# At most four row gathers under way on GpSimd in a decoder block with expert retrieval

**Profiler page.** The page is one execution under the profiler, slowest core; times in us unless marked ns, Lnnn a source line. Parts: engine busy times, 40 slices in busy tenths (PEclk is TensorE's granted clock), DMA queues, the critical chain, the costliest instruction groups (busy, mean ns, idle before and its releaser), DMA issues.

```text
span 1003.1 us, 8411 instructions
## 1 busy us (share of the span) xinstructions
PE 795.6 (79%) x2726; PEld 460.2 (46%) x2726; DVE 603.0 (60%) x1359; ACT 192.6 (19%) x483; POOL 492.6 (49%) x529
## 2 busy tenths in 40 slices
PE   5999999999595779768595969775876958595684
PEld 5867588867352435334252524342433524252231
DVE  6345674236786575846557484744775574775646
ACT  1112222201312121213032112212130321212111
POOL 1000000000767566766666666666666666667562
PEclk8799999999797889898897988896878978797797
DMA  9999956572999999999999999999999999999895
GB/s 348 368 374 338 341 192 247 190 253 85 353 363 384 321 377 371 381 352 370 360 360 362 369 374 369 380 361 371 332 376 348 372 363 361 377 353 413 295 375 219
DMA packets 112282, 338.48 MB, mean 337 GB/s; under 512 B 9184, under 2 KB 20976, under 8 KB 112112
## 3 DMA queue, kind: packets, MB, share of 16 engines
q0 software_dynamic: 73728, 268.47, 70.8%
q1 hardware_dynamic: 35936, 67.11, 18.7%
q10 hardware_dynamic: 2576, 2.37, 0.8%
HBM read 336.87 MB, written 1.05 MB: 337 GB/s over the span
## 4 chain that ended last, share of the span: by engine, by line
PE 38%; POOL 19%; issue 13%; DVE 11%; another core or an unknown queue 10%; DMA 7%; ACT 1%; SPq 0%; DVEq 0%; POOLq 0%; ACTq 0%
POOL ring L351 19%; PE bank L1159 16%; PE bank L987 10%; DVE ring L832 5%; DMA ring<-in_peer_u_dram,small 3%; PE bank L1090 3%; PE bank L980 3%; DMA ring<-in_peer_v_dram,small 2%; PE bank L1123 2%; DMA ring<-in_w_cond_dram 1%; PE bank L1104 1%; DVE ln L609 1%; PE h_ps L953 1%; ACT h_sb L519 1%
## 5 line engine op out<-in xcount | busy, mean ns | idle before, releaser
L832 DVE CUSTOM_DVE_ANT_0 ring<-ring,h_ps 128x1024 f32<-128x1024 f32 x256 | 309.6, 1221 | 198.7 <-DMA ring<-in_peer_u_dram,small 179.6
L351 POOL DMA_INDIRECT ring<-in_peer_u_dram,small x256 | 247.1, 965 | 291.3 <-DVE small L813 202.7
L1159 PE MATMUL bank<-ring,small 128*128 128x512 f32 x512 | 257.9, 668 | 143.6 <-issue 82.4
L351 POOL DMA_INDIRECT ring<-in_peer_v_dram,small x256 | 241.6, 944 | 159.2 <-issue 67.7
L1159 PE MATMUL bank<-ring,h_sb 128*128 128x512 f32 x500 | 232.0, 624 | 28.1 <-ACT h_sb L519 20.1
L1159 PEld LDWEIGHTS bank<-ring,small 128*128 128x128 f32 x512 | 109.1, 217 | 282.9 <-issue 282.9
L1159 PEld LDWEIGHTS bank<-ring,h_sb 128*128 128x128 f32 x500 | 99.4, 202 | 151.1 <-issue 150.6
L987 PE MATMUL bank<-hT,ring 128*128 128x256 f32 x448 | 101.4, 386 | 1.1 <-ACT hT L402 1.1
L987 PEld LDWEIGHTS bank<-hT,ring 128*128 128x128 f32 x448 | 85.7, 193 | 16.0 <-issue 4.4
L1123 PE MATMUL bank<-hT,wpq 128*128 128x128 f32 x512 | 64.2, 280 | 10.0 <-issue 9.6
L1123 PEld LDWEIGHTS bank<-hT,wpq 128*128 128x128 f32 x512 | 62.4, 195 | 18.7 <-issue 18.0
(11 more groups left out here) (159 smaller groups left out, 508.1 us busy)
## 6 DMA issues: line engine op xcount, KB each, us to landing
ring<-in_w_cond_dram SPq DMA_DIRECT2D x10, 2048.0 KB, 13.9
ring<-in_w_in_dram SPq DMA_DIRECT2D x8, 2048.0 KB, 12.8
wpq<-in_w_peer_q_dram SPq DMA_DIRECT2D x8, 1024.0 KB, 12.0
ring<-in_w_cond_dram SPq DMA_DIRECT2D x4, 1024.0 KB, 14.5
ring<-in_w_out_dram SPq DMA_DIRECT2D x2, 2048.0 KB, 10.8
ring<-in_peer_u_dram,small POOLq DMA_INDIRECT x256
ring<-in_peer_v_dram,small POOLq DMA_INDIRECT x256
ring<-in_w_in_dram SPq DMA_DIRECT2D x2, 1024.0 KB, 15.7
```

The costliest lines, as they stand in the source:

```text
L351: nc.gpsimd.indirect_dma_start(out=dst[e], out_offset=None, in_=table[0], in_offset=bass.IndirectOffsetOnAxis(ap=idx[:, k:k + 1], axis=0)) ...
L832: V.tensor_tensor_reduce(u_ring[e], u_ring[e], h_ps[:], 1.0, 0.0, ALU.mult, ALU.add, acol[:, g, e:e + 1]).then_inc(dots_done, 1)
L1159: last = T.matmul(bank[ACC_BANKS[t][m]][:], diag_of(p, g)[:, e, :], v_ring[e][:, m * BLK:(m + 1) * BLK], start=False, stop=end, skip_group ...
```

**Timings so far.**

| | before |
|---|---|
| median of 3 runs | 1006.95 us (999.93 to 1008.94) |
| the profiled execution, its own time | 1004.91 us |
| the profiled execution, its span | 1003.1 us |
| TensorE busy | 795.6 us (79%) |
| VectorE busy | 603.0 us (60%) |
| GpSimd busy | 492.6 us (49%) |
| ScalarE busy | 192.6 us (19%) |
| GpSimd's gather queue, share of the DMA engines | 70.8%, 268.47 MB |
| all DMA over the span | 338.48 MB, mean 337 GB/s |

**Computes.**

```python
def _peer(h, w_peer_q, peer_sub_keys, peer_u, peer_v):
    ...
    expert_idx = jnp.take_along_axis(cand_idx, best_pos, axis=-1)
    g = jax.nn.softmax(best_s, axis=-1).astype(h.dtype)
    ...
    def one(args):                       # 128 tokens, 128 experts each
        hb, ib, gb = args
        u = peer_u[ib]
        a = jax.nn.gelu(jnp.einsum('td,ted->te', hb, u), approximate=False)
        return jnp.einsum('te,ted->td', gb * a, peer_v[ib])
```

**Change tried.** Ahead of a gather GpSimd now waits until the gather issued four before it has landed, on the semaphore of that gather's own slot. For the first four u gathers of a group these are the last four v gathers of the group before, for the first four v gathers the last four u gathers of the same group. The very first four gathers have none ahead of them.

```diff
--- before.py
+++ after.py
@@ -64,6 +64,7 @@
 GT1, SH2, SC2, GT2 = range(4)
 LN_G, LN_B = 0, 1
 UROW, VROW, ROWS = 4, 12, 16
+IN_FLIGHT = 4
 
 
 
@@ -352,6 +353,11 @@
                         out=dst[e], out_offset=None, in_=table[0],
                         in_offset=bass.IndirectOffsetOnAxis(ap=idx[:, k:k + 1], axis=0)).then_inc(landed[e], 16)
 
+                def row_landed(m):
+
+                    n, kind, e = m // (2 * GROUP), m // GROUP % 2, m % GROUP
+                    pool.wait_ge(v_in[e] if kind else u_in[e], 16 * (n + 1))
+
                 pool.wait_ge(idx_ready, p + 1)
                 for g in range(2):
                     n = 2 * p + g
@@ -359,10 +365,13 @@
 
                     pool.wait_ge(dots_done, GROUP * n + GROUP)
                     for e in range(GROUP):
+                        if 2 * GROUP * n + e >= IN_FLIGHT:
+                            row_landed(2 * GROUP * n + e - IN_FLIGHT)
                         gather(peer_u, u_ring, e, first + e, u_in)
                     for e in range(GROUP):
                         if e % 2 == 0:
                             pool.wait_ge(v_used, GROUP * n + e + 2)
+                        row_landed(2 * GROUP * n + GROUP + e - IN_FLIGHT)
                         gather(peer_v, v_ring, e, first + e, v_in)
 
             for i in range(0, PAIRS // 2):
```

**After the run.** Change in run time: +8.0%.

With the waits the kernel takes 1086.84 us (median of 10 runs, 1079.25 to 1090.37), against 1006.05 us of the kernel before in the same comparison (10 runs). The ratio is 1.0798, 95% interval 1.0759 to 1.0837: 81 us slower, outside the predicted range of 990 to 1050 us. The profiled execution took a span of 1086.7 us, against 1003.1.

The account below looks back on a forecast made before the run. The prediction took the stream of 512 gathers to be bound by the DMA transfers. It summed 1006.95 + 20 (508 gathers slowed by the cap) - 2 (sooner end) to about 1025 us, range 990 to 1050.

Parts of the forecast that it names:

- direction and path: Whole gather stream: the change removes nothing, adds 508 waits on GpSimd; about 20 us slower, all on the path.
- the way of a row: Start of the gather stream: the fourth row, three ahead of it, takes 5.92 us from issue to use.
- the division by four: Gather stream with four rows under way: one row can pass every 5.92 / 4 = 1.48 us, against 1.44 now.
- a small term: Pace of 508 gathers, 1.48 against 1.44 us: 508 x 0.04 = 20 us added.
- the old pauses: GpSimd's pauses of today between gathers, such as 2.96 us ahead of 816.29: claimed not to add to the new waits.
- the end comes sooner after the last gather: End of the kernel: the last rows land sooner, giving back a microsecond or two.
- The strongest way to the other side: Gather stream: 4.62 us a row allows 1.16, long pauses go, 1.41 us a row gives 992 us; faster by over 1%: 0.22.
- the DMA share: Gather stream between 249 and 985 us: DMA engines' share of 0.97, read as the stream being bound by the transfers.

**Why the prediction was wrong.**

**The main cause.** The kernel is 8.0% slower because four row gathers under way aren't enough to keep the DMA engines at the pace that they had. A row takes 5.86 us from its issue to its landing, GpSimd takes 0.61 us more in the mean until the gather that waited for it starts, and 6.47 / 4 = 1.62 us a row is more than the 1.44 us of before. Measured from the first gather to the last were 1.60 us, and 0.163 us x 511 gathers are 83 of the 83.6 us by which the span grew. With the same waits for the row eight ahead the kernel took 1012.75 us beside 1010.49 of before (ratio 1.0017, 0.9993 to 1.0042), with five 1014.29, with three 1234.99: the cost is the depth, not the waits.

**Right: direction and path.** The prediction said that the stream of gathers sets the end, that the change only adds waiting to it, and that all of this lies on the path. The busy time of the engines stayed, and the stream's pace accounts for the whole loss. It also said that the transfers bound the stream of before. That is not shown: GpSimd's own spacing of 1.24 us (0.94 busy, 0.30 to the next) and its long pauses, 103.3 us over 511 gathers, fill about the 1.44 us, and no run tells how far the transfers caused these pauses.

**Right: the way of a row.** It was read as 5.92 us, from issue to dot product, on the fourth row of the stream, which had three rows ahead of it. The mean from issue to landing over the stream with four under way is 5.86 us. That a single row came so near the mean is in part luck: single rows took 5.3 to 6.0 us in a stretch of 30 us.

**Wrong: the division by four.** The prediction divided the way of a row by the rows under way: "With four under way one row can pass every 5.92 / 4 = 1.48 us". This takes the next gather to start at the moment a row lands. It starts later by 0.26 us where the gather itself waits for the landing, by 0.76 us where a separate wait instruction stands ahead of it, and by more where GpSimd is still at work on another gather (0.94 us each). This turn of GpSimd is 0.61 us in the mean; over four rows it is 0.15 us a row, 78 us over 511 rows; the forecast had nothing there and put the whole loss at 20 us. The rows of before could have told of a part: the second gather after a landing can't start sooner than 1.24 us after the first, and landings don't come evenly. The turn itself stood there too, on GpSimd's waits for other things, in the chain of the kernel before (start, duration, what):

```profile
260.13 0.26 issue
...
942.50 0.02 POOLq L360
942.52 0.72 issue
943.24 0.94 POOL ring L351
```

The first piece is what passed between the end of a v gather's wait for a ring slot, which the gather itself carried, and its start; the others are a u gather behind a separate wait for the dot products. With the two waits written in the other order, so that the gather carries the landing wait, the mean turn was 0.34 us and the kernel took 1063.55 us.

**Why a small term made a large error.** The added time was the difference of two nearly equal paces, 1.48 and 1.44 us. A tenth of a microsecond left out of one of them is 51 us at the end. A range of 990 to 1050 us was too narrow for a difference of 0.04 us that had been read from one row.

**Right: the old pauses aren't added.** GpSimd's long pauses for other things than landings were 103.3 us before and 12.1 after: at the slower pace nearly all slots are free in time. Pauses of 242.4 us that end with a landing replace them and take in idle time that no wait accounted for (144.5 us before, 79.7 after), so that the net loss is a third of these pauses.

**Right: the end comes sooner after the last gather**, by 18.8 - 17.0 = 1.8 us, where one or two were forecast.

**The strongest way to the other side** assumed that a row needs only the 4.62 us of the first one, which had nothing ahead of it, and so 1.16 us a row with four. In the stream the way is longer, 5.86 us in the mean with four under way and 5.21 with three, and the turn comes on top.

**What was read into the DMA share.** The share of 0.97 was taken for engines that are full as long as rows wait. In the window from 400 to 500 us it fell to 0.92, by 5%, while the rate fell from 368 to 326 GB/s, by 11%. Per GB/s the share rose from 0.97 / 368 = 0.00264 to 0.92 / 326 = 0.00282, by 7%. The recorded time of packets of the same 4 KB, between 250 and 1000 us, has a median of 159 ns in both kernels and a mean of 172 ns before and 183 after: it contains more than the moving of bytes, probably waiting, though no run shows for what. So a high share didn't tell that the engines had nothing to spare. The Trainium skill says in "Perfetto Trace Analysis", section "Identifying the Most-Contended Engine", that the busy time of the 16 DMA engines misleads and that HBM utilization should be read instead; this window agrees.

**What to carry to other kernels.**

A cap on transfers under way sets a pace: (time from issue to landing + time from landing to the next issue) / cap. Both terms are needed, and the cap must leave a margin over the pace that the stream has without it; here four was short by 11%, and five came within 0.4% of the kernel before. The turn can be read ahead of such a change from any wait that the same engine already has. Where a gather had two waits, the one written first in the source was the one that it carried itself: write the one that ends last in time there, which was worth 23 us here (30 by the ratios) without any other change.

**What the runs showed of the hardware.**

- A GpSimd gather that carries its wait started 0.26 us after the landing, and one behind a separate wait instruction 0.76 us after it (medians 0.27 and 0.76): that instruction ended 0.02 to 0.04 us after the landing, and 0.72 us passed before the gather began. What fills the 0.72 us no run here shows. The Trainium skill says in "Perfetto Trace Analysis", section "Identifying Dependency Chains", that an instruction that waits on several engines may have separate wait instructions put ahead of it; the pieces marked POOLq in the chain agree.
- The 16 increments of a landing come 1.67 us apart from first to last, in the mean of the 344 rows whose 16 are all recorded with four under way (the first 4.21 us after the issue). A wait for the whole row is a wait for its slowest part, about a row's pace of 1.60 us behind its fastest. The Trainium skill says in "DMA: Bandwidth & Descriptors", section "Why a DMA increments its semaphore by 16 and not by 1", that up to 16 DMA engines finish a transfer independently and the semaphore counts them; the records agree. Whether a cap that waits for a part of the increments would have paid was not tried; VectorE and TensorE would still need the whole row.
- The way of a row, from issue to landing, grew by 0.65 us from three under way to four (5.21, 5.86 us), far less than a row's pace of 1.60 us. The first row of the stream before, with nothing ahead of it, already took 4.62 us to its use, so most of the way is no queueing behind other rows.
- A landing wait that holds isn't always a loss: with five under way pauses of 45.0 us ended with a landing, and the kernel was slower by 0.4%, since the other long pauses were 36.5 us shorter than before.
